# The first quarter's shift in two steps, with the first two weight pieces in halves around the second

**Trace summary.** How to read it: one execution, slowest core, us unless ns; L and a number is a source line. 1 busy time by engine, 2 the same in 40 slices (tenths; PEclk the granted TensorE clock), 3 DMA queues, 4 the chain that set the end, 5 groups by cost and what they waited for, 6 DMA issues and landing times.

```text
span 945.4 us, 10234 instructions
## 1 busy us (share of the span) xinstructions
PE 911.3 (96%) x4195; PEld 732.3 (77%) x4195; DVE 691.7 (73%) x780; ACT 419.6 (44%) x382; POOL 9.9 (1%) x27
## 2 busy tenths in 40 slices
PE   1899999999999999999999999999999999999996
PEld 1567677888888888888877777888888888888884
DVE  4767696878968777767778886685686978856653
ACT  3436243645344334443375655347434343434342
POOL 2000000000000000000000000000000000000000
PEclk9999999999999999999999999999999999999998
DMA  9999999955446656655545456657779999955512
GB/s 333 387 386 387 339 354 371 319 199 178 137 158 207 211 179 193 208 179 177 181 135 174 138 160 148 212 166 155 269 248 394 376 316 310 323 207 183 179 45 89
DMA packets 108494, 220.01 MB, mean 233 GB/s; under 512 B 3888, under 2 KB 4480, under 8 KB 107680
## 3 DMA queue, kind: packets, MB, share of 16 engines
q1 hardware_dynamic: 106752, 213.15, 66.6%
q0 software_dynamic: 1120, 5.43, 1.5%
q10 hardware_dynamic: 576, 0.79, 0.2%
HBM read 217.25 MB, written 2.10 MB: 232 GB/s over the span
## 4 chain that ended last, share of the span: by engine, by line
PE 92%; DVE 2%; DMA 2%; ACT 2%; SPq 1%; issue 1%; ACTq 0%; DVEq 0%
PE acc_even L1157 13%; PE acc_even L1159 13%; PE acc_even L1158 13%; PE acc_odd L1157 13%; PE acc_odd L1158 13%; PE acc_odd L1159 12%; PE side_a L1157 2%; PE side_a L1159 2%; PE side_a L1158 2%; PE side_b L1199 2%; DMA raw<-in_w_ada 2%; PE side_b L1157 1%; PE side_b L1159 1%; PE side_b L1158 1%; PE side_a L1184 1%; PE side_b L1184 1%
## 5 line engine op out<-in xcount | busy, mean ns | idle before, releaser
L709 DVE TENSOR_TENSOR wl<-raw,wh 128x2048 fp32r<-128x2048 f32 x151 | 345.3, 2290 | 165.7 <-ACT wh L446 165.3
L446 ACT ACTIVATE wh<-raw 128x2048 fp32r<-128x2048 f32 x151 | 288.1, 1913 | 282.0 <-PE acc_even L1159 109.4
L1157 PE MATMUL acc_even<-wh,act_h 128*128 128x512 f32 x432 | 172.0, 398 | 2.6 <-DVE act_l L789 2.2
L1157 PE MATMUL acc_odd<-wh,act_h 128*128 128x512 f32 x432 | 169.9, 393 | 0.2 <-DVE wl L709 0.2
L1159 PE MATMUL acc_even<-wh,act_l 128*128 128x512 f32 x432 | 169.1, 391 | 0.0
L1158 PE MATMUL acc_even<-wl,act_h 128*128 128x512 f32 x432 | 168.8, 391 | 0.0
L1158 PE MATMUL acc_odd<-wl,act_h 128*128 128x512 f32 x432 | 168.2, 389 | 0.0
L1159 PE MATMUL acc_odd<-wh,act_l 128*128 128x512 f32 x432 | 168.2, 389 | 0.0
L888 DVE SCALAR_TENSOR_TENSOR conv_slots<-conv_slots,taps 128x256 f32<-128x256 f32 x240 | 100.3, 480 | 0.2
L1157 PEld LDWEIGHTS acc_even<-wh,act_h 128*128 128x128 f32 x432 | 81.5, 189 | 22.7 <-issue 5.1
L1157 PEld LDWEIGHTS acc_odd<-wh,act_h 128*128 128x128 f32 x432 | 81.1, 188 | 19.6 <-issue 2.2
(11 more groups left out here) (275 smaller groups left out, 888.6 us busy)
## 6 DMA issues: line engine op xcount, KB each, us to landing
raw<-in_w_in SPq DMA_DIRECT2D x107, 1024.0 KB, 5.1
raw<-in_w_ada SPq DMA_DIRECT2D x48, 1024.0 KB, 8.8
raw<-in_w_out SPq DMA_DIRECT2D x16, 1024.0 KB, 5.0
raw<-in_w_branch_pool SPq DMA_DIRECT2D x8, 1024.0 KB, 5.0
raw<-in_w_branch_attn SPq DMA_DIRECT2D x16, 512.0 KB, 6.7
raw<-in_w_branch_conv SPq DMA_DIRECT2D x8, 1024.0 KB, 6.9
raw<-in_conv_pw SPq DMA_DIRECT2D x4, 1024.0 KB, 6.4
x_tok<-in_x SPq DMA_DIRECT2D x2, 1024.0 KB, 9.3
```

The lines of the kernel that those rows point to most:

```text
L446: nc.scalar.activation(wh[:, m % RING], raw[SLOT_OF[g]][:, :, :], ACT.Copy).then_inc(high_done, 1)
L709: nc.vector.tensor_tensor(wl[:, m % RING], raw[SLOT_OF[load_of(m)]][:, :, :], wh[:, m % RING].bitcast(F32), ALU.subtract).then_inc(raw_don ...
L1157: nc.tensor.matmul(sums, xh, wh[:, slot, i, :], start=begin, stop=False)
```

**Starting point.**

| what | value |
|---|---|
| median of 3 runs | 947.83 us (947.66 to 948.02) |
| the profiled execution's own time | 947.48 us |
| its span in the profile | 945.4 us |
| TensorE (PE) busy | 911.3 us, 96% |
| VectorE (DVE) busy | 691.7 us, 73% |
| ScalarE (ACT) busy | 419.6 us, 44% |
| share of TensorE in the chain that ended last | 92% |
| HBM traffic over the span | 232 GB/s |

**Reference program.**

```python
c_act = jax.nn.silu(c)
mod = c_act @ w_ada[l] + b_ada[l]                 # 2048 -> 3 * 2048
shift, scale, gate = jnp.split(mod, 3, axis=-1)
h = rms_norm(x, norm_g[l]) * (1 + scale[:, None]) + shift[:, None]
proj = h @ w_in[l]                                # 2048 -> 13824, split into the branches
...
```

**Patch.** The shift of the first quarter is loaded and summed in two steps of two K tiles of `h` each (256 columns, all 2,048 rows of `w_ada`, in two loads of 1 MB). The first two weight pieces are transferred, split and multiplied in halves: the first halves of both come behind the first step, then the loads of the second step, then the second halves. On TensorE the second step's shift products stand between the first half of the first piece and the first half of the second. The number of bytes and of products is the same.

```diff
-LOADS = [(_kind, 0, _i) for _kind in ("scale", "shift") for _i in range(4)]
+LOADS = [("scale", 0, _i) for _i in range(4)] + [("first_shift", 0, _i) for _i in range(2)]
+LOADS += [("weights", 0, 0), ("weights", 1, 0)] + [("first_shift", 1, _i) for _i in range(2)]
+HALVED = 2
 for _k in range(QUARTERS):
     for _j in range(WIDTH):
-        LOADS += [("weights", WIDTH * _k + _j, 0)]
+        if _k or _j >= HALVED:
+            LOADS += [("weights", WIDTH * _k + _j, 0)]
...
+TRANSFERS = []
+for _g, _load in enumerate(LOADS):
+    _halved = _load[0] == "weights" and _load[1] < HALVED
+    TRANSFERS += [(_g, 0, PK // 2 if _halved else PK)]
+    if _load == ("first_shift", 1, 1):
+        TRANSFERS += [(LOAD_OF["weights", _m, 0], PK // 2, PK) for _m in range(HALVED)]
...
+                if kind == "first_shift":
+                    sp.dma_start(wide(g), w_ada[:, 8 * i:8 * (i + 1), SEQ * q:SEQ * (q + 1)]
+                                 ).then_inc(loaded[SLOT_OF[g]], 16)
+                    continue
...
+            def copy_first_shift(n):
+                cols = slice(SEQ * n, SEQ * (n + 1))
+                spread(shift_rows[:, cols], pb[:, cols], shift_done, 2 * (n + 1), shift_copied)
...
-            copy_shift(0)
+            copy_first_shift(0)
             first_split_tile(0)
             first_split_tile(1)
             modulate_tile(0)
             modulate_tile(1)
-            first_split_rest()
+            split_half(1, 0)
+            copy_first_shift(1)
+            split_half(0, 1)
             modulate_tile(2)
             modulate_tile(3)
+            split_half(1, 1)
...
+            def first_columns(n):
+
+                dve.wait_ge(mod_t, n + 1)
+                at = slice(2 * n, 2 * n + 2)
+                groups = pb[:, SEQ * n:SEQ * (n + 1)].rearrange("p (t g r) -> p t g r", t=2, g=PK)[:, :, :, 0]
+                chained(nc.vector.tensor_reduce(mod_shift[:, at], groups, AX, ALU.add))
+                nc.vector.tensor_tensor(mod_shift[:, at], mod_shift[:, at], vec[:, V_B_ADA + 2 * n:V_B_ADA + 2 * n + 2],
+                                        ALU.add).then_inc(mod_ready, 1)
...
             first_split_tile(0)
-            modulation_columns(0)
+            first_columns(0)
             hidden_tile(0)
             first_split_tile(1)
             hidden_tile(1)
-            first_split_rest()
+            split_half(1, 0)
+            first_columns(1)
             hidden_tile(2)
+            split_half(0, 1)
             hidden_tile(3)
+            split_half(1, 1)
...
+            def half_piece(m, half, sums, tiles=(0, 1)):
+
+                for i in [PK // 2 * half + t for t in tiles]:
                     pe.wait_ge(h_ready, i + 1)
-                    if i < PK // 2:
-                        pe.wait_ge(first_low, i + 1)
-                    if i == PK // 2:
-                        pe.wait_ge(raw_done, raws(load_of(0)))
+                    if half:
+                        pe.wait_ge(raw_done, raws(load_of(m)))
+                    else:
+                        pe.wait_ge(first_low, m + 2 if m else i + 1)
                     for h in range(TH):
-                        ins = products(act_h, act_l, i, 0, i, sums[:, h, :], h, i == 0, False)
-                ins.then_inc(used, 1)
+                        ins = products(act_h, act_l, i, m, i, sums[:, h, :], h, i == 0, False)
+                if half:
+                    ins.then_inc(used, 1)
...
+            def first_shift_piece(n, i):
+
+                g = LOAD_OF["first_shift", n, i]
+                pe.wait_ge(loaded[SLOT_OF[g]], landed(g))
+                if n and i == 0:
+                    pe.wait_ge(mod_ready, n)
+                for t in range(2 * PK):
+                    rows = slice(QUAD * (t % PK), QUAD * (t % PK + 1))
+                    ins = nc.tensor.matmul(pb[rows, SEQ * n:SEQ * (n + 1)], c_wide[:, 2 * PK * i + t, :], wide(g)[:, t, :],
+                                           start=(i == 0 and t < PK), stop=(i == 1 and t >= PK),
+                                           tile_position=(0, QUAD * (t % PK)))
+                ins.then_inc(shift_done, 1)
+
+            def first_modulation(n):
+                pe.wait_ge(shift_copied, n + 1)
+                for t in (2 * n, 2 * n + 1):
+                    ins = nc.tensor.transpose(pb[:, P * t:P * (t + 1)], shift_rows[:, P * t:P * (t + 1)], ident[:, :])
+                ins.then_inc(mod_t, 1)
...
             x_transposes(1)
-            shift_piece(0, 0)
+            first_shift_piece(0, 0)
             x_transposes(2)
-            shift_piece(0, 1)
-            x_transposes(3)
...
-            shift_piece(0, 2)
+            first_shift_piece(0, 1)
+            x_transposes(3)
+            first_modulation(0)
             scale_sums(0).then_inc(first_scale_t, 1)
-            shift_piece(0, 3)
-            modulation(0)
             pe.wait_ge(x_copied, 4)
             pe.wait_ge(vec_ready, 1)
+            half_piece(0, 0, sums_of("a0"))
+            first_shift_piece(1, 0)
+            first_shift_piece(1, 1)
+            half_piece(1, 0, sums_of("b0"), (0,))
+            first_modulation(1)
+            half_piece(1, 0, sums_of("b0"), (1,))
+            half_piece(0, 1, sums_of("a0"))
+            half_piece(1, 1, sums_of("b0"))
+            shift_piece(1, 0)
             for k in range(QUARTERS - 1):
...
```

More of the change, by code:

```diff
@@ L96, in landed, with on_pe @@
     return sum((32 if by_heads(load) else 16) for s, load in zip(SLOT_OF[:g + 1], LOADS) if s == SLOT_OF[g])
+def on_pe(load):
+    return load[0] in ("shift", "first_shift")
 def shifts(g):
-    return sum(load[0] == "shift" for load in LOADS[:g + 1])
+    return sum(on_pe(load) for load in LOADS[:g + 1])
 def raws(g):
@@ L254, in program @@
         c_spread, first_scale_t = sem("c_spread"), sem("first_scale_transposed")
-        first_loaded, first_high, first_low = sem("first_half_loaded"), sem("first_half_high"), sem("first_half_low")
+        first_loaded = [sem(f"first_half_loaded_{m}") for m in range(HALVED)]
+        first_high, first_low = sem("first_half_high"), sem("first_half_low")
         part_copied, part_added, part_done = sem("part_copied"), sem("part_added"), sem("part_done")
@@ L333, in scale_columns, with wide @@
             return pb[:, 1:1 + PK] if q else pb[:, COLS:COLS + PK]
+        def wide(g):
+            return raw[SLOT_OF[g]][:, :, :].rearrange("p k c -> p (k c)").rearrange("p (k c) -> p k c", c=SEQ)
         def x_side(b):
@@ L357, in _ @@
             sp.dma_start(c_in, a["c"][0].rearrange("(p k) -> p k", k=KT)).then_inc(c_loaded, 16)
-            for g, (kind, q, i) in enumerate(LOADS):
-                if g == 1:
+            for n, (g, first, end) in enumerate(TRANSFERS):
+                kind, q, i = LOADS[g]
+                if n == 1:
                     for h in range(TH):
@@ L362, in _ @@
                 before = BEFORE[g]
[L363 to L366, removed]
+                if first == 0 and before >= 0:
+                    if on_pe(LOADS[before]):
+                        sp.wait_ge(shift_done, shifts(before))
+                    else:
+                        sp.wait_ge(raw_done, raws(before))
+                if kind == "first_shift":
+                    sp.dma_start(wide(g), w_ada[:, 8 * i:8 * (i + 1), SEQ * q:SEQ * (q + 1)]
+                                 ).then_inc(loaded[SLOT_OF[g]], 16)
+                    continue
                 if kind == "weights":
@@ L379, in _ @@
                     continue
[L380 to L386, removed]
+                sp.dma_start(raw[SLOT_OF[g]][:, first:end, :], w[:, k0 + first:k0 + end, col:col + COLS]
+                             ).then_inc(loaded[SLOT_OF[g]] if end == PK else first_loaded[q], 16)
             for h in range(TH):
@@ L472, in copy_shift, with split_half @@
                 spread(shift_rows[:, :], pb[:, 0:COLS], shift_done, 4 * (q + 1), shift_copied)
+            def copy_first_shift(n):
+                cols = slice(SEQ * n, SEQ * (n + 1))
+                spread(shift_rows[:, cols], pb[:, cols], shift_done, 2 * (n + 1), shift_copied)
             def first_split_tile(t):
-                act.wait_ge(first_loaded, 16)
+                act.wait_ge(first_loaded[0], 16)
                 nc.scalar.activation(wh[:, 0, t, :], raw[SLOT_OF[load_of(0)]][:, t, :], ACT.Copy).then_inc(first_high, 1)
[L479 to L484, removed]
+            def split_half(m, half):
+                g = load_of(m)
+                tiles = slice(PK // 2 * half, PK // 2 * (half + 1))
+                if half:
+                    act.wait_ge(loaded[SLOT_OF[g]], landed(g))
+                else:
+                    act.wait_ge(first_loaded[m], 16)
+                nc.scalar.activation(wh[:, m, tiles, :], raw[SLOT_OF[g]][:, tiles, :], ACT.Copy
+                                     ).then_inc(high_done if half else first_high, 1)
             def modulate_tile(t):
-                act.wait_ge(mod_ready, 1)
```

(60 more changed lines are left out.)

**Estimate beforehand.** The prediction took the kernel to be bound until 37.28 us by the chain to the first product, then by transfers as well as TensorE. 947.8 + 5 - 0.5 gave 952.3 us, range 948.8 to 955.0.

**Effect.** Change in run time: +0.73%.

The changed kernel takes 954.68 us (median of 4 runs, 953.84 to 956.61) against 947.91 us before (4 runs, 947.66 to 948.02): ratio 1.0073, 95% interval 1.0058 to 1.0088, so it is slower by 6.8 us. The forecast was slower, 952.3 us, with a range of 948.8 to 955.0.

A forecast was written before the change was run, and what follows sets the result against it.

The forecast's parts named there:

- The ring: Two loads wait for second half splits, until about 47.8 and 49.9 us; the load queue runs dry 5 to 6 us.
- What the hole costs: At the seventh weight piece, with about 1 us to spare, late loads make TensorE end about 5 us late.
- The gain at the front: Before the first product: two megabytes of shift leave, so it comes at about 36.7 us, 0.5 us sooner.
- The order of the start: Among the first two pieces: 2 us of shift products, 0.4 us of transposes; TensorE through at about 53 us.
- The prediction's other outcome: First product 3 to 4 us earlier, half splits done before queue drains: near 945 us; faster by over 0.2%: 0.13.
- the later loss contains the earlier one: TensorE's end about 5 us late from the dry queue already includes the loss at the first two pieces, not added.

**Why the prediction came out right in direction, and 2.4 us short in size.**

The main cause of the 6.8 us is that the queue of loads runs dry. The change puts the second half splits of the first two weight pieces behind the second step's modulation, and the loads that reuse their slots (quarter two's first scale load and the fourth weight piece) are held until 46.8 and 48.7 us. Transfers worth 4.9 us are missing from 42 to 50 us, a stretch in which the kernel before moves data without a pause at 386 GB/s. Giving these two loads slots of their own brought the changed kernel from 954.68 to 951.04 us; holding the queue at the first of them in the kernel before, with everything else left as it was, made a hole of 6.4 us and cost 7.2 us (955.42 against 948.25 us); moving only the splits ahead of the modulation brought 949.25 us.

- The ring (right). The prediction had the slots free at 47.8 and 49.9 us, the queue empty from 43.4 us, and 5 to 6 us lost there. The splits ended at 46.77 and 48.69 us, and the hole was worth 4.9 us. The place of the two splits in VectorE's and ScalarE's order is all that makes it: with only that changed, the transfers went on at 387 GB/s from 42 to 50 us.
- What the hole costs (mechanism right, place wrong, size short). The prediction let the delay end at the seventh piece, with 1 us of slack, and put 5 us on the whole. TensorE was hit earlier, at the second half of the fourth piece: the fifth weight load landed 5.7 us late (63.32 against 57.59 us), ScalarE rounded it first and copied TensorE's bank out behind it, and TensorE waited 2.5 us. Then came a term that the sum did not have: about 1 us behind the wait the clock fell to half, the lower of its two levels (1.2 instead of 2.4 GHz), and half a piece took 4.5 us instead of 2.7. By the trace's sum these 1.8 us make up most of the 2.4 us that the forecast of 952.3 us lacks to 954.68; no run takes the half clock away alone. The place itself doesn't matter: with that copy moved ahead of the rounding the kernel took 955.26 us, and TensorE waited at shift loads and at the splits of the sixth and seventh pieces instead.
- The gain at the front (small, as forecast, though three times the size). Two megabytes fewer ahead of the first weights are 5.4 us of transfer at 2.7 us each, but the first product came only 1.55 us sooner (35.73 against 37.28 us); 0.5 us was forecast. The size was off because steps in between were shorter than their rows before: the first shift work took 1.33 us instead of 1.93, the third transposes of x 1.09 instead of 1.97. That is in part luck of the traced execution and not the change: with the start of before and only the queue held later, the same two steps took 1.07 and 1.10 us, and in one traced execution with the same start as the changed kernel (only a ScalarE copy of some 25 us later stood elsewhere) they took 1.51 and 1.97 us and the first product came at 36.94 us, near the 36.7 that was forecast. The shift's transposes, put at about 1 us, took 0.66 us before and 0.44 after. That the rest of the 5.4 us went nowhere is the forecast's reason: the transposes of x, their copies, the shift's copy and the scale sums follow in order (7.7 us from the landing of the second shift load at 28.05 us to the first product), and between the last scale sum, at 32.97 us, and the first product TensorE had nothing to do.
- The order of the start (right). Shift products of 1.9 us and the transposes came in between, and TensorE waited 1.5 us for VectorE; both pieces were done at 52.57 us, where 53 was forecast and 50.53 measured before. With the loads in slots of their own this alone costs 2.8 us; with the splits moved ahead 1.3 us are left. TensorE's work is the same as before, so what moves behind the first product is not saved. The prediction's other outcome, near 945 us if the half splits are done before the queue drains and the first product comes 3 to 4 us earlier, had half of its condition in that last run (the splits were done at 41.7 us) and still ended at 949.25 us. How the last 1.3 us divide between the half clock at the start, the second step's way and the loads with rows of 1 KB was not tried.
- That the later loss contains the earlier one (right in the main). 2.8 us for the start without the hole and 7.2 us for a hole without the start would be 10.0 us; the change costs 6.8. How much of the difference is overlap isn't shown exactly, as the hole made alone was 1.5 us longer.

The prediction left the 1 KB rows of the new shift loads out. They are a small term: two such loads let TensorE begin 3.0 us apart (25.09 and 28.10 us), two with rows of 2 KB 2.7 us apart (24.91 and 27.62 us, in the kernel before with the queue held later), and they are still there in the run that ends 1.3 us above the kernel before.

**What to carry to other kernels.**

Where loads go through a ring of slots in one queue, a piece that is used in two halves frees its slot only with the second half: before an order is changed, list for each load of the next ten microseconds what frees its slot, and compare that with the time at which the queue runs out of loads already issued. Work that frees a buffer and waits for nothing else (here a split of data that had long landed) belongs ahead of work that waits for another engine, in the order of every engine it passes through. And a wait of TensorE may cost more than its length, as the half clock behind it has to be paid too.

**What the runs showed of the hardware that was not expected.**

Loads with rows of 1 KB were slower than those with 2 KB, with the DMA engines just as busy. While they ran, the changed kernel moved 352 GB/s from 20 to 24 us at a DMA share of 1.09; the kernel before, with 2 KB rows, moved 387 GB/s at 1.05 in the same stretch, 10% more. From 20 to 25 us 1,630 of the changed kernel's 1,685 DMA packets were under 2 KB, and 29 of 972 before. The Trainium skill ("DMA: Bandwidth & Descriptors", Specifications) gives 512 B as the least size for the full rate of the line; here 1 KB rows from this layout did not reach it, and the measurement decides.

TensorE's clock did not fall behind every wait. It fell behind 2.5 us without work at 63 us (0.58 from 66 to 70 us), and with ScalarE's copy moved ahead of the late rounding it stayed up behind single waits of 1.28 and 1.41 us that ended at 69.6 and 77.7 us and fell only with one of 1.17 us that ended at 87.4 us. The Trainium skill ("TensorE: Matmul & The Clock Gate", Part 1) says that the gate's ratio was seen at two values only, half and full, and the trace agrees: products lie 0.43 us apart or 0.23 us apart, and values like 0.58 are stretches that contain both.
